# Decode states of the even mixer: query matmuls with masked queries as weights and the flipped state moving

## The diff under test

Queries and state change places. The queries are written into `q_all`, a zeroed part of the prompt's query tile: for each head, half of the channels and sample a block of 32 columns that is zero but for the sample's own four. With such a block as weights (96x32) and the flipped state as the moving operand (192 columns) a product has the sample's queries in their own four of 32 output partitions and zeros elsewhere. Four states are queried together, in four column groups (output partitions 0, 32, 64, 96), into one bank for each two heads (7 and 2); `cT` has eight places instead of three. The sums lie by token then, and one group holds two samples; at the end six matmuls with the constant `fold` as the moving operand add the four groups and turn the result back to channels, in bank 7. The tokens' own values go by token into the first group (`own_tokens`), after a zero fill of 384 columns. VectorE's last product moves behind the update of n.

```diff
+    put("fold", (p[:, None] % 32) == np.arange(32)[None, :])
-        cT = [... for i in range(3)]
+        cT = [... for i in range(8)]
+        q_all = qT[:, 0:4, 0:2 * NB * 32]
+        q_of = q_all.rearrange("p h (d b t) -> p h d b t", d=2, b=NB)
+        y_tok = [kT[:, i, 0:2 * DH] for i in range(2)]
 # pool_even, behind the stores of each head's c_p and n_p
+                if hd == 2:
+                    po.wait_ge(s_done, 3 * H4)
+                    po.memset(q_all, 0.0).then_inc(zeroed, 1)
 # pe_even_decode
-            pe.wait_ge(cp_ready, H4)
-            pe.matmul(ps[:, 7, 0:192], ident, const("zeros")[:, 0:1].broadcast_to([128, 192]), start=True, stop=False, ...)
             for hd in (0, 2, 1, 3):
                 for c, a, b, e in pieces(hd):
-                    pe.matmul(ps[a:b, 7, 32 * c:32 * c + 32], vtok[0:TS, 4, DH * hd + e:DH * hd + e + b - a], wts[0:TS, hd], ...)
+            def own_tokens(i):
+                pe.matmul(ps[:, (7, 2)[i], 0:2 * DH], ident, const("zeros")[:, 0:1].broadcast_to([128, 2 * DH]), start=True, ...)
+                for u in range(2):
+                    hd = 2 * i + u
+                    pe.matmul(ps[0:TS, (7, 2)[i], DH * u:DH * u + DH], wts[0:TS, hd],
+                              vtok[0:TS, 4, DH * hd:DH * hd + DH], start=False, stop=False, ...)
+
+            def query(g):
+                hd, q = g // 2, g % 2
+                if g == 4:
+                    pe.wait_ge(ddve_ready, RDN)
+                    own_tokens(1)
+                pe.wait_ge(cT_ready, 4 * g + 4)
+                for d in range(2):
+                    for r in range(4):
+                        mm = pe.matmul(ps[32 * r:32 * r + 32, (7, 2)[hd // 2], DH * (hd % 2):DH * (hd % 2) + DH],
+                                       q_of[0:EC, hd, d, 4 * q + r], cT[(4 * g + r) % 8][0:EC, d, :],
+                                       start=False, stop=(d == 1), tile_position=(0, 32 * r), ...)
+                mm.then_inc(cq_done, 1)
+
             pe.wait_ge(ktok_ready, 8)
+            pe.wait_ge(cp_ready, H4)
+            own_tokens(0)
-            for n in range(NB * H4):
+            for n in range(NB * H4 + 1):
                 ...
-                pe.wait_ge(cT_ready, n + 1)
-                for c, a, bb, e in pieces(hd):
-                    for d in range(2):
-                        mm = pe.matmul(ps[a:bb, 7, 32 * c + NT * b:32 * c + NT * b + NT], cT[n % 3][0:EC, d, e:e + bb - a],
-                                       qd[0:EC, 2 * hd + d, NT * b:NT * b + NT], ...)
-                mm.then_inc(cq_done, 1)
+                if n % 4 == 0 and n > 0:
+                    query(n // 4 - 1)
             ...
+            pe.wait_ge(dact_ready, Y_TOK + 1)
+            for c in range(6):
+                mm = pe.matmul(ps[:, 7, 32 * c:32 * c + 32], y_tok[c // 3][:, 128 * (c % 3):128 * (c % 3) + 128], const("fold"),
+                               start=True, stop=True)
+            mm.then_inc(dd_done, 1)
 # act_even
+            act.wait_ge(zeroed, 3)
-                q = act.copy(pair(qd, dst, 4)[to:to + n], pair(aq, src, 3)[at:at + n])
+                q = act.copy(q_to(dst, to, n), pair(aq, src, 3)[at:at + n].rearrange("p h (b t) -> p h b t", b=NB))
             for n in range(NB * H4):
                 act.wait_ge(ct_done, n + 1)
-                if n >= 3:
-                    act.wait_ge(cq_done, n - 2)
+                if n >= 8 and n % 4 == 0:
+                    act.wait_ge(cq_done, n // 4 - 1)
                 act.copy(cT[n % 8][0:EC], ...).then_inc(cT_ready, 1)
+                if n == 23:
+                    act.wait_ge(cq_done, 4)
+                    act.copy(y_tok[0], ps[:, 7, 0:2 * DH]).then_inc(dact_ready, 1)
+            act.wait_ge(cq_done, 8)
+            act.copy(y_tok[1], ps[:, 2, 0:2 * DH]).then_inc(dact_ready, 1)
 # dve_even: the product into ogT moves behind the update of nS, and waits for dd_done 4
```

## What the kernel has to compute

```
s   = einsum('bhtd,bhsd->bhts', qc, kc) * w
num = einsum('bhts,bhse->bhte', s, vc) + a[..., None] * einsum('bhed,bhtd->bhte', c, qc)
den = sum(s, axis=-1) + a * einsum('bhd,bhtd->bht', n, qc)
h   = num / maximum(abs(den), exp(-mt))[..., None]
c_new = decay * c + einsum('bhs,bhse,bhsd->bhed', wk, vc, kc)
n_new = decay * n + einsum('bhs,bhsd->bhd', wk, kc)
```

## The kernel as it stood

| | before |
|---|---|
| median of 3 runs | 2879.94 us (2878.95 to 2886.45) |
| the profiled execution | 2874.91 us |
| its span | 2873.3 us |
| TensorE busy | 2661.2 us (93%) |
| VectorE / ScalarE / GpSimd busy | 916.0 / 611.8 / 308.6 us |
| mean granted TensorE clock | 0.936 |
| chain that ended last | TensorE 86%, of it L351 (feed-forward) 56%, L1200 2% |

### One profiled run, no edit

One profiled execution on the slowest core, in us unless ns is written; L12 is line 12 of the kernel. 1 busy time (PEld: TensorE's weight loads), 2 busy tenths in 40 slices (PEclk: granted clock), 3 DMA queues, 4 the chain that ended last, 5 costly groups with the idle time before them and its releaser, 6 DMA issues.

```text
span 2873.3 us, 45873 instructions
## 1 busy us (share of the span) xinstructions
PE 2661.2 (93%) x19056; PEld 2429.3 (85%) x19056; DVE 916.0 (32%) x1356; ACT 611.8 (21%) x883; POOL 308.6 (11%) x432
## 2 busy tenths in 40 slices
PE   7999998999998999998999999979858768999998
PEld 7999998987877999998999985745546546999997
DVE  4333325225214332325323320026522222432332
ACT  3211223231103211222212120025411111211122
POOL 0000003101200000000000003047613420000000
PEclk9999999999589999999999998969888879999999
DMA  5223222221113223221222223112034513223211
GB/s 169 81 66 104 75 78 71 90 67 38 50 46 117 80 66 113 70 94 60 80 96 88 66 81 129 45 34 72 25 97 146 138 50 88 88 73 103 88 56 50
DMA packets 219997, 232.16 MB, mean 81 GB/s; under 512 B 14649, under 2 KB 207466, under 8 KB 219656
## 3 DMA queue, kind: packets, MB, share of 16 engines
q1 hardware_dynamic: 209088, 202.66, 22.3%
q0 software_dynamic: 10144, 25.34, 2.8%
q10 hardware_dynamic: 624, 2.23, 0.2%
HBM read 220.87 MB, written 13.55 MB: 82 GB/s over the span
## 4 chain that ended last, share of the span: by engine, by line
PE 86%; issue 4%; DVE 3%; POOL 3%; POOLq 2%; ACT 1%; SPq 1%; DMA 0%; DVEq 0%; ACTq 0%
PE ps L351 56%; PE ps L953 6%; PE ps L939 4%; PE ps L926 2%; PE ps L919 2%; PE ps L1765 2%; PE ps L1200 2%; PE ps L1839 1%; POOL pages_t L1679 1%; POOLq L1677 1%; PE ps L1850 1%; PE ps L1896 1%; PE ps L1868 1%; PE ps L1055 1%; POOL ring L1650 1%
## 5 line engine op out<-in xcount | busy, mean ns | idle before, releaser
L351 PE MATMUL ps<-h_hi,w_split 128*128 128x272 f32 x5632 | 942.4, 289 | 35.2 <-DVE h_lo L589 30.9
L351 PEld LDWEIGHTS ps<-h_hi,w_split 128*128 128x128 f32 x5632 | 800.7, 189 | 37.7 <-issue 37.7
L351 PE MATMUL ps<-h_lo,w_split 128*128 128x272 f32 x2816 | 586.8, 290 | 0.0
L351 PE MATMUL ps<-g_hi,w_split 128*128 128x272 f32 x2816 | 476.3, 290 | 0.0
L351 PEld LDWEIGHTS ps<-h_lo,w_split 128*128 128x128 f32 x2816 | 445.6, 190 | 0.0
L351 PEld LDWEIGHTS ps<-g_hi,w_split 128*128 128x128 f32 x2816 | 399.8, 189 | 1.9
L422 ACT CAST w_split<-ring 128x2048 fp32r<-128x2048 f32 (+2 forms) x148 | 247.5, 1673 | 388.7 <-PE ps L351 388.7
L429 DVE TENSOR_TENSOR w_split<-ring,w_split 128x2048 fp32r<-128x2048 f32 (+2 forms) x152 | 305.2, 2008 | 48.0 <-ACT w_split L422 47.9
L351 PE MATMUL ps<-g_lo,w_split 128*128 128x272 f32 x1408 | 291.5, 288 | 0.0
L465 DVE TENSOR_TENSOR ns<-ns,ps 128x544 f32<-128x544 f32 x88 | 63.5, 722 | 677.9 <-ACT ns L443 677.9
L443 ACT ACTIVATE ns<-ps 128x544 f32<-128x544 f32 x88 | 55.0, 625 | 786.9 <-PE ps L351 786.8
(11 more groups left out here) (386 smaller groups left out, 2459.3 us busy)
## 6 DMA issues: line engine op xcount, KB each, us to landing
ring<-in_w_ffn_in_dram SPq DMA_DIRECT2D x88, 1024.0 KB, 7.5
ring<-in_w_ffn_out_dram SPq DMA_DIRECT2D x48, 768.0 KB, 4.7
pages_t<-in_cache_nsa_kv_dram SPq DMA_DIRECT2D x128, 128.0 KB, 2.2
ring<-in_w_in_even_dram SPq DMA_DIRECT2D x13, 1024.0 KB, 5.3
pages_t<-in_cache_nsa_kv_dram POOLq DMA_DIRECT2D x144, 64.0 KB, 2.2
ring<-in_w_ffn_out_dram SPq DMA_DIRECT2D x16, 512.0 KB, 5.3
pages_t<-in_cache_nsa_kv_dram SPq DMA_DIRECT2D x112, 64.0 KB, 1.9
ring<-in_w_in_odd_dram SPq DMA_DIRECT2D x8, 768.0 KB, 5.6
```

The lines of the kernel that those rows point to most:

```text
L351: mm = pe.matmul(ps[:, b + s, 0:HALF], w, v[:, HALF * s:HALF * s + HALF], start=first and q == 0, stop=last and q == 2)
```

## Measured

Faster: a run takes 1.5% less time than it did.

| | kernel before | changed kernel |
|---|---|---|
| median of 4 runs each, on one chip | 2881.8 us (2879.0 to 2886.5) | 2836.0 us (2832.4 to 2847.5) |
| profiled execution, its span | 2874.9, 2873.3 us | 2836.0, 2834.3 us |
| mean granted clock of that execution | 0.936 | 0.946 |

The ratio is 0.985, with a 95% interval of 0.982 to 0.988: 45.8 us gone, where 48.1 were forecast.

What follows compares the result with a forecast made beforehand. TensorE itself, at clock 0.50, was taken to bound the decode state loop. Loop -44.7, L1206 -1.4, tail +0.6, L939 -0.9 and ahead of the loop -1.7 sum to -48.1 us: 2879.9 to 2832 us, range 2825 to 2857.

Steps and rivals of the forecast that it cites:

- the loop, if 0.50 throughout: Decode state loop with the clock staying at 0.50: 51.2 us against 79.1, that is -27.9 us.
- first four states, next four: Start of the state loop: 4.6 and 6.1 us, both still at clock 0.50, before 1.00 is granted.
- step of four states at 1.00: State loop at full clock: four flips and two groups 3.3 us plus a 0.3 us stall, 3.6 us.
- loop: The whole state loop, mostly at 1.00: 34.4 us instead of 79.1, -44.7 us.
- ahead of the loop: Before the state loop: own-token lines L1171 and L1164 go, a new zero fill and matmuls come; net -1.7 us.
- L1206 (L1227): Unshared 192-column matmuls ending the state loop's work: at clock 1.00 they take 4 x 0.325 us, -1.4 us.
- tail behind it: From L1206's end to L939: six fold matmuls, VectorE's product and hand-overs replace four VectorE steps; +2.5 us, +0.6 at 1.00.
- L939's first eight records: Right after the decode part: L939's slow start, worth 1.85 us, is half regained, -0.9 us.
- The column groups: Loop queries: four column groups run side by side, 1.54 us per group at 0.50, instead of queueing for 5.34 us.
- The clock: State loop: 1.00 is granted within the first two groups of four states and stays, as no gap opens.
- rival (1): State loop: the clock stays at 0.50, so only -27.1 us, 2853 us in all; chance 0.28.
- Edits at nothing: GpSimd's zero fill, about 2.1 us, hides in an 8.34 us wait; nine q copies cost 0 to 1 us, normally hidden.

Runs made afterwards that it cites:

- four-column run: Changed kernel with the old four-column matmuls put back beside the new queries, into unused bank columns that nothing reads: 2897.2 us (one run; kernel before beside it 2877.5).

## Afterwards

### Why the prediction was right, and where it was off

| step | predicted | measured |
|---|---|---|
| a query group at 0.50, at 1.00 | 1.54, 0.8 us | 1.44, 0.79 |
| the loop, if 0.50 throughout | 51.2 | 50.2 (four-column run) |
| first four states, next four | 4.6, 6.1 | 4.43, 5.27 (clock rose within) |
| step of four states at 1.00 | 3.6 | 3.57 |
| loop | -44.7 | -45.3 |
| ahead of the loop | -1.7 | -0.6 |
| L1206 (L1227) | -1.4 | -1.3 |
| tail behind it | +0.6 | +0.7 |
| L939's first eight records | -0.9 | 0 |

**The column groups** run side by side, as the earlier trace rows had it. The loading of weights for a next group hides behind matmuls in flight; the timeline has 16 loads of 96x32 within the 0.86 us of their 16 matmuls, all on the same rows:

```profile
754.87 0.48 PEld L1198 LDWEIGHTS ps<-h,arena_t 96*32 96x32 f32 x16 [0.25 <-ACT h L1355]
...
754.87 0.86 PE L1198 MATMUL ps<-h,arena_t 96*32 96x192 f32 x16
```

TensorE: Matmul & The Clock Gate of the Trainium skill, section Part 3: Packing small matmuls, would have these loads overlap matmuls only where the row group differs, though its own table counts a speedup of 2.38 for three column groups. The trace disagrees: in the run with one column group 16 loads on the same rows and columns take 2.41 us and yet the group takes 2.72, against 2.60 for eight matmuls alone. That the groups would queue was the prediction's step and not the Trainium skill's, and the queue of that run is one of matmuls, not of loads.

**The clock** rose early, and that carried the forecast over rival (1). The reason given was that the four-column work is gone, and that flips and 192-column work are what is left. The runs bear out the first part: the clock stays at 0.50 when the four-column matmuls stand beside everything else. Of the second part they show that the outer products are 192-column work enough: it rises without the queries too. The point of the rise was forecast less well than the table makes it look: 9 us here, but 14 in the two later profiles, where 10.7 had been taken. The gaps of some 0.2 to 0.3 us, which the prediction both priced and denied ("as no gap opens"), did not bring the clock down in the loop. The Trainium skill, TensorE: Matmul & The Clock Gate, section Part 4: PE-mode transpose, says that transposes don't engage the full clock; taken as the prediction took it, a loop that is half flips would have stayed low, and in the run without queries it rose.

**The loop at 1.00** came out as costed, stall included: flips of two states, drain, copy and hand-overs, with the wait seen as 0.48 us of ScalarE's copy L1355 in the chain and 0.23 us of idle TensorE. VectorE does come next, as in the forecast: without queries the step of four states is 3.29 us and its updates lead the chain. The forecast for it was 3.35. In pairs, with queries, the step is 3.22 to 3.30 with TensorE idle for 0.02 of 12.0 us, so there TensorE and VectorE are level.

**Ahead of the loop** a term was mis-sized. The new own tokens cost 1.43 + 1.42 us as worked out (2.87), and L1171 and L1164 went; but L1175, the same instructions as L1173, rose from 17.5% of 14.6 us to 26.6% of 13.9, 2.56 to 3.70 us. L1171's 3.7 us had been taken whole, by its share of the chain; with 1.15 us more on its neighbour only 2.55 were gained. The chain in order of time shows how, first before, then after:

```profile
720.65 0.70 PE ps L1176 x4
721.35 0.56 PE ps L1171 x2
721.91 0.43 PE ps L1173 x2
...
728.15 0.70 PE ps L1178 x4
728.85 0.56 PE ps L1175 x2
729.41 1.13 PE ps L1178 x4
```

The price goes with the place and not with the line: L1171 stood first behind L1176 and L1173 second; now L1175 stands first, and its eight pieces are L1171's, 0.56, 0.34, 0.56, 0.34, 0.42, 0.56, 0.35, 0.56. What went is the second place, 2.56 us. Why the first place costs more no run tried.

**L939's start** was expected to regain half of its 1.85 us, because the loop ahead would run at 1.00. The loop did, but at 777.5 the clock was at 0.50 again (the fourth row by stretch in the first table), and the eight records took 3.79 us against 3.75. It fell inside the fold, with TensorE busy and ahead of the 0.50 us wait for VectorE. The first run with flips in pairs has the same wait there and came through it at 1.00, with eight records in 1.95 us. The changed kernel's stretch, then that run's:

```profile
776.40:776.90 0.50, 0.50 (x3) 0.42 (x2) 0.28 (x1) 0.00 (x0) 0.00 (x0) 0.50 0.00 0
...
784.00:786.00 2.00, 2.00 (x9) 1.67 (x10) 0.00 (x0) 0.00 (x0) 0.53 (x1) 1.00 0.08 12
```

So the wait alone does not bring it down; what does stays open.

**Edits at nothing** were nothing. The nine copies of q took 2.26 us before and after. GpSimd's fill took 1.82 us (2.1 estimated), and the wait ahead of the last c_p store fell from 8.34 us to 6.53:

```profile
708.46 1.82 POOL L897 MEMSET arena_t<- 128x2048 f32 x1
...
716.81 0.65 POOL L892 DMA_DIRECT2D out_dram<-ring  x1 [6.53 <-ACT ring L1327]
```

The sum for the decode part was -47.2 us without L939's term, and -46.4 was measured. Its tail has a slip: with the fold's 3.4 us halved, +2.5 becomes +0.8 and not +0.6. The forecast of 2832 us lies 4 us under the median. That the whole came out so near has some luck in it, since the two profiled executions differ by 39.0 us only, for the stage of L1062, of which the prediction had no word.

### What to carry to other kernels

Where a product has only a few moving columns, the columns are little of what is paid: at L1206's 0.667 us for 192 columns, four would be 0.014 us (an estimate), and a product of L1200 took 0.34. So let the small operand be the weights, masked so that each result falls into its own place, let the wide one move, and put four such products into four column groups; 128 small matmuls of 44.0 us became 64 of 7.0. Ask then what clock the new mix of work gets, because a stretch can be busy without a gap and still stand at half the clock, and here that second effect was 16 of 45 us. And price what the shorter loop leaves standing by each step at the higher clock, because there the next wait, of which nothing was seen at 0.50, is already 0.23 us of a step of 3.57.

### What the runs showed of the hardware that was not expected

- Busy TensorE time is not enough for 1.00: 94.1 us of flips, outer products, queries and four-column matmuls without a gap were granted 0.50 throughout, and the same work without the four-column matmuls was granted 1.00 from 9 us on.
- Nor did an idle time of 0.50 us take it away: the changed kernel's clock had fallen just ahead of it, with TensorE busy, and the first run in pairs kept 1.00 across it.
- When the clock rises is not a property of the program alone. Three profiles of the changed kernel have the rise 9, 14 and 14 us into the loop, two of the kernel with flips in pairs 12 and 26, and one with pairs and no fill 3.5. What decides it stays open.
- A stage that the change doesn't touch, L1062's, stood at 0.50 for 17 us in the profile after, with 28 records at 12.18 us instead of 7.17. It went with the wider constants in the profiles and with no measured loss of time; its cause wasn't found.
- A small matmul's price went with its place: with L1171 gone, L1175 took over its 3.7 us piece by piece, and what was saved was the second place, 2.56 us.
